# Diagonal token blocks as single fp32 products, and a stream ring of seven pairs

**Trace summary.** How to read it: one execution, slowest core, us unless ns; L and a number is a source line. 1 busy time by engine, 2 the same in 40 slices (tenths; PEclk the granted TensorE clock), 3 DMA queues, 4 the chain that set the end, 5 groups by cost and what they waited for, 6 DMA issues and landing times.

```text
span 646.8 us, 9763 instructions; the slowest of 8 cores (643.1 to 646.8 us)
## 1 busy us (share of the span) xinstructions
PE 587.0 (91%) x4080; PEld 345.4 (53%) x4080; DVE 172.5 (27%) x329; ACT 153.0 (24%) x327; POOL 18.5 (3%) x23
## 2 busy tenths in 40 slices
PE   5589999999999998999999899999999899976674
PEld 2125666666666663454566566666666548721111
DVE  2211333331322337221691413000133430021002
ACT  1111443242442421221211311111344422100010
POOL 1000300000000000000000000000000000000000
PEclk9989999999999998999999999999999999999998
DMA  8999999999999999999999999999999999999994
GB/s 264 338 340 345 339 324 298 313 340 338 336 322 329 335 313 341 276 295 336 339 343 337 340 317 341 338 339 335 335 309 342 343 344 344 320 333 340 342 342 145
DMA packets 29565, 210.12 MB, mean 325 GB/s; under 512 B 3409, under 2 KB 3537, under 8 KB 4305
## 3 DMA queue, kind: packets, MB, share of 16 engines
q1 hardware_dynamic: 29522, 209.50, 97.3%
HBM read 208.96 MB, written 0.52 MB: 324 GB/s over the span
## 4 chain that ended last, share of the span: by engine, by line
PE 73%; DMA 20%; DVE 4%; ACT 1%; issue 1%; SPq 0%; DVEq 0%; ACTq 0%
PE ps L954 30%; DMA raw<-stream 20%; PE ps L1098 7%; PE ps L974 6%; PE ps L1077 5%; PE ps L1032 4%; PE ps L1078 4%; PE ps L1079 4%; PE ps L1034 3%; PE ps L1033 3%; PE ps L988 2%; PE ps L1002 1%; PE ps L1140 1%; PE ps L1149 1%; PE ps L1107 1%
## 5 line engine op out<-in xcount | busy, mean ns | idle before, releaser
L954 PE MATMUL ps<-raw,own 128*64 128x512 f32 x832 | 202.4, 614 | 16.3 <-DMA raw<-stream 14.0
L954 PEld LDWEIGHTS ps<-raw,own 128*64 128x64 f32 x832 | 54.4, 139 | 109.0 <-issue 83.5
L814 ACT ACTIVATE ut<-ps,nw 128x512 f32<-128x512 f32 (+1 forms) x48 | 29.5, 615 | 158.3 <-PE ps L1079 158.3
L1386 DVE SCALAR_TENSOR_TENSOR tr<-ps,nw,tr 128x512 fp32r<-128x512 f32 (+1 forms) x48 | 31.8, 662 | 128.0 <-ACT tr L796 128.0
L1032 PE MATMUL ps<-tile,tr 128*128 128x256 f32 (+3 forms) x160 | 57.9, 362 | 0.0
L974 PEld LDWEIGHTS ps<-raw,q 128*64 128x64 f32 x768 | 43.4, 137 | 22.6 <-issue 22.2
L1077 PE MATMUL ps<-pt_hi,xh 128*128 128x256 f32 (+3 forms) x160 | 53.3, 333 | 0.6 <-DVE mark L1480 0.6
L974 PE MATMUL ps<-raw,q 128*64 128x128 f32 x768 | 51.4, 275 | 1.9 <-DVE tr L1386 1.0
L1098 PE MATMUL ps<-raw,ut 128*64 128x128 f32 x768 | 52.3, 279 | 0.0
L785 ACT ACTIVATE kz<-ps 128x512 f32<-128x512 f32 (+1 forms) x48 | 25.3, 527 | 109.2 <-PE ps L974 109.0
L1078 PE MATMUL ps<-pt_lo,xh 128*128 128x256 f32 (+3 forms) x160 | 50.5, 316 | 0.0
(11 more groups left out here) (177 smaller groups left out, 485.8 us busy)
## 6 DMA issues: line engine op xcount, KB each, us to landing
raw<-stream SPq DMA_DIRECT2D x197, 1024.0 KB, 11.5
raw<-stream SPq DMA_DIRECT2D x2, 512.0 KB, 15.9
ik_raw<-ikw SPq DMA_DIRECT2D x1, 640.0 KB, 22.6
x_again<-own_rows SPq DMA_DIRECT2D x1, 512.0 KB, 3.8
out<-o_rows SPq DMA_DIRECT2D x2, 256.0 KB, 2.0
cst<-consts SPq DMA_DIRECT2D x1, 130.0 KB, 3.9
nw<-norms SPq DMA_DIRECT2D x1, 20.0 KB, 3.7
post_row<-post_w SPq DMA_DIRECT2D x1, 8.0 KB
```

The costliest lines, as they stand in the source:

```text
L814: nc.scalar.activation(dst, src, ACT.Copy, scale=nw[:, col:col + 1]).then_inc(u_ready, 1)
L954: ins = mm(ps[T * par:T * par + T, GROUP_BANKS[p], :], rows[:, k, :], w[:, GC * par:GC * par + GC], start=k == 0, stop=k == units_of(name) ...
L1386: V.scalar_tensor_tensor(out=lo, in0=ps[:, keys_bank(n), 0:columns(m)], scalar=nw[:, col:col + 1], in1=hi.bitcast(F32), op0=ALU.mult, op1= ...
```

**Old kernel.**

| | before |
|---|---|
| time, median of 3 runs | 655.71 us (653.08 to 656.28) |
| the profiled execution's own time | 648.6 us |
| its span (slowest core, 7) | 646.8 us |
| spans of the 8 cores | 643.1 to 646.8 us |
| TensorE busy | 587.0 us, 91% |
| VectorE / ScalarE / GpSimd busy | 172.5 / 153.0 / 18.5 us |
| read from HBM, mean rate of all transfers | 208.96 MB, 325 GB/s |
| DMA queue of the stream | 97.3% of 16 engines' span |
| chain of waits: TensorE / DMA / VectorE | 73% / 20% / 4% |

**Task.**

```
h = rms_norm(x, pre_norm_w);  z = h @ w_in          # one projection for all three branches
o_ret = retention(rq, rk * 128**-0.5, rv)           # 8 heads of 128, decay per head, causal
o_dsa = dsa_attention(aq, ak, av, iq, ik, iw, top_k)  # indexer picks 128 keys per query, causal softmax
y_mem = silu(mg) * memory_cross_attention(mq, mem, mem_norm_w, w_mem_kv)
merged = sigmoid(g_ret)*(y_ret @ w_up_ret) + sigmoid(g_dsa)*(y_dsa @ w_up_dsa) + sigmoid(g_mem)*(y_mem @ w_up_mem)
x + rms_norm(merged @ w_o, post_norm_w)
```

**Change tried.** Three things. (1) In retention and sparse attention, a value step's last token block (block 3, 128 columns), and a score step's diagonal blocks 0 and 3 (128 columns each), are made as one product of unrounded fp32 instead of three fp32r products; the score step of block 3 is then 384 wide with three products and 128 wide with one. ScalarE copies the unrounded parts out (one more instruction for each turned tile, each key step and two rounds of turned weights; GpSimd one more for each x unit), and the index keys' products become 384 wide and one of 128. (2) The rest of x is kept for 768 of 1024 columns; with that room the stream's ring has seven pairs, not six. (3) The table of costs is changed, so the units are dealt anew, and some small steps (turned weights, spread factors) come one or two places later.

```diff
-PAIRS = 6
+PAIRS = 7
-COST = {"T": 0.53, "S": 1.2, "S2": 0.9, "U": 2.15, ...
+COST = {"T": 0.53, "S": 1.15, "S2": 0.75, "U": 2.0, ...
-COPIED, SPLIT_UP, GROUP_READ = 1.1, 2.0, 1.3
+COPIED, SPLIT_UP, GROUP_READ = 1.1, 2.2, 1.3
-CUT = 800
+SPLIT_COLS = 3 * P
+CUT = {"x": 576, "m": 800}
+ROUNDED = {"x": 3 * UNIT // 4, "m": UNIT}
...
-        xl, at_xl = place("xl", [P, 8, UNIT], F32R)
+        at_xl = room(3 * 8192)
+        xl, _ = place("xl", [P, 8, 3 * UNIT // 4], F32R, at=at_xl)
+        xh_whole, _ = place("xh_whole", [P, 8, UNIT], at=at_xh)
+        ml, _ = place("ml", [P, 4, UNIT], F32R, at=at_xl)
...
@@ ScalarE, turned tokens and keys
+                if it[0] == "xt":
+                    nc.scalar.activation(whole[it[1] % TILES][:, :, :], ends(ps[:, MISC, :]), ACT.Copy)
+                    nc.scalar.activation(turned_tile(it)[:, 0, :], ps[:, MISC, 0:SPLIT_COLS], ACT.Copy).then_inc(xt_hi, 1)
+                    return
...
+                src = ps[:, keys_bank(n), 0:columns(m)]
+                if m != M:
+                    nc.scalar.activation(t_whole(n), ends(src), ACT.Copy, scale=nw[:, col:col + 1])
+                    src = src[:, P:]
+                nc.scalar.activation(t_parts(n)[0], src, ACT.Copy, scale=nw[:, col:col + 1]).then_inc(t_hi, 1)
...
@@ score_step
-                    rows = [(q_hi[:, j], q_lo[:, j], scores[...], P * (j + 1),
-                             j > 1 or j == 1 and m == R) for j in ((3, 2), (0, 1))[half]]
+                    own_block = [t_whole(n)[:, e] for e in range(2)], [whole[a % TILES][:, e, :] for e in range(2)]
+                    rows = [(parts[0][:, P * j - P:P * j], parts[1][:, P * j - P:P * j],
+                             scores[:, score_at(m, j):score_at(m, j) + P * min(j + 1, 3)], P * min(j + 1, 3),
+                             j > 1 or j == 1 and m == R) for j in ((3, 2), (1,))[half]]
+                    if half == 1:
+                        mm(scores[:, score_at(m, 0):score_at(m, 0) + P], own_block[0][0], own_block[1][0],
+                           start=False, stop=last, skip_group_check=True)
...
+                if m != M and half == 0:
+                    at = score_at(m, 3) + 3 * P
+                    mm(scores[:, at:at + P], own_block[0][1], own_block[1][1], start=False, stop=last, skip_group_check=True)
@@ value_sums
+                    if m != M and k == BLOCKS - 1:
+                        ins = mm(dst[:, col:], xh_whole[:, i, at:at + P], pt_whole[m][:, :],
+                                 start=False, stop=True, skip_group_check=True)
+                        continue
@@ index_keys
-                        ins = mm(ps[:, MISC, :], iks[:, k, 0:2 * IDX_DIM], tile[:, part, :],
-                                 start=k == 2 * n and part == 0, stop=k == 2 * n + 1 and part == 1)
+                        mm(ps[:, MISC, 0:SPLIT_COLS], iks[:, k, 0:2 * IDX_DIM], tile[:, part, :],
+                           start=k == 2 * n and part == 0, stop=k == 2 * n + 1 and part == 1, skip_group_check=True)
+                    ins = mm(ps[:, MISC, SPLIT_COLS:], iks[:, k, 0:2 * IDX_DIM].bitcast(F32), whole[k % TILES][:, 1, :],
+                             start=False, stop=k == 2 * n + 1, skip_group_check=True)
```

More of the change, by code:

```diff
@@ L75 @@
 PT_ROUNDS = ((0,), (1, 3), (2,))
-PAIRS = 6
+PAIRS = 7
 WOVEN = 3
 LAG, TILES = 3, 5
-COST = {"T": 0.53, "S": 1.2, "S2": 0.9, "U": 2.15, "turn": 0.55, "PT": 0.55, "xt": 0.55, "mt": 0.55, "spread": 0.5, "ik": 1.0,
+COST = {"T": 0.53, "S": 1.15, "S2": 0.75, "U": 2.0, "turn": 0.55, "PT": 0.55, "xt": 0.55, "mt": 0.55, "spread": 0.5, "ik": 1.0,
         "idx": 0.55, "spare": 0.4, "score": 1.1, "iw": 1.0, "iw2": 0.3, "key": 0.97, "val": 0.93}
 MEMORY_COST = {"T": 0.3, "S": 0.45, "S2": 0.4, "U": 0.9}
-READING = {"xt": 2.1, "mt": 2.1, "PT": 2.1, "ik": 1.2, "idx": 1.1, "turn": 1.3, "spread": 2.0, "spare": 1.3, "iw": 0.6,
+READING = {"xt": 2.3, "mt": 2.1, "PT": 2.1, "ik": 1.2, "idx": 1.1, "turn": 1.3, "spread": 2.0, "spare": 1.3, "iw": 0.6,
            "iw2": 0.6, "score": 2.0}
 PROJECTION_COST, UNIT_US, FIRST_LANDED, SHORTEST_FETCH = 0.875, 1.55, 10.7, 7.0
-COPIED, SPLIT_UP, GROUP_READ = 1.1, 2.0, 1.3
+COPIED, SPLIT_UP, GROUP_READ = 1.1, 2.2, 1.3
 MEM_FILLS, KEPT_BACK = 7, 4
@@ L252, in make_schedule @@
     reserve = MEM_FILLS + KEPT_BACK
-    waiting = deque([("ik", 7), None, ("PT", R, 0), ("PT", R, 1), ("PT", R, 2)] +
+    waiting = deque([("ik", 7), None, None, ("PT", R, 0), ("PT", R, 1), ("PT", R, 2)] +
                     [("idx", n) for n in range(8)] + [("score",)])
@@ L344, in make_schedule @@
             emit("scores out")
-        elif s == 2:
             second = len(units)
@@ L362, in make_schedule @@
                     for r in range(3):
-                        after(5 + 2 * r, "PT", A, r)
+                        after(6 + 2 * r, "PT", A, r)
         elif s == 16:
@@ L381, in make_schedule @@
             emit("factors", 0)
-            after(2, "spread", 0)
+            after(4, "spread", 0)
     last_key_step(3 * KT - 1)
@@ L504, in build @@
         xh, at_xh = place("xh", [P, 8, UNIT], F32R)
-        xl, at_xl = place("xl", [P, 8, UNIT], F32R)
+        at_xl = room(3 * 8192)
+        xl, _ = place("xl", [P, 8, 3 * UNIT // 4], F32R, at=at_xl)
+        xh_whole, _ = place("xh_whole", [P, 8, UNIT], at=at_xh)
+        ml, _ = place("ml", [P, 4, UNIT], F32R, at=at_xl)
         tr, at_tr = place("tr", [P, 2, 2, 8 * T], F32R)
+        tr_whole, _ = place("tr_whole", [P, 2, 2 * SPLIT_COLS + 2 * P], at=at_tr)
         ut, _ = place("ut", [P, 2, 8 * T], at=at_tr)
@@ L514, in build @@
         at_idx = room(12288)
-        pt_hi, pt_lo = {}, {}
+        pt_hi, pt_lo, pt_whole = {}, {}, {}
         for m, at, n in ((R, at_ptr, SPAN), (A, at_pta, SPAN), (M, at_ptm, GC)):
@@ L518, in build @@
             pt_lo[m], _ = place(f"pt_lo{m}", [P, n], F32R, at=at + 4 * n)
+            if m != M:
+                pt_whole[m], _ = place(f"pt_whole{m}", [P, P], at=at + 4 * PT_AT[BLOCKS - 1])
         pw, _ = place("pw", [P, SPAN])
@@ L548, in build @@
         tile_at = [room(4096) for _ in range(3)] + [at_sq + 4096, at_pta]
-        tiles = [place(f"tile{n}", [P, 2, SEQ], F32R, at=at)[0] for n, at in enumerate(tile_at)]
+        tiles = [place(f"tile{n}", [P, 2, SPLIT_COLS], F32R, at=at)[0] for n, at in enumerate(tile_at)]
+        whole = [place(f"whole{n}", [P, 2, P], at=at + 8 * SPLIT_COLS)[0] for n, at in enumerate(tile_at)]
+        mem_tiles = [place(f"mem_tile{n}", [P, 2, SEQ], F32R, at=at)[0] for n, at in enumerate(tile_at[:3])]
         twice, ident = cst[:, 0:P], cst[:, P + 4:]
@@ L558, in build @@
         ik_w, _ = place("ik_w", [P, KT, IDX_DIM], at=at_xl + 16384)
-        junk, _ = place("junk", [P, 2, GC], at=at_xl + 24576)
+        junk, _ = place("junk", [P, 2, GC], at=at_xl + 20480)
         iq_s, _ = place("iq_s", [P, 8, 2, T], F32R, at=at_idx)
@@ L610, in split_parts, with ends @@
         def split_parts(u):
-            i = UNITS[u][1]
-            return raw_place(u), xh[:, i, :], xl[:, i, :]
+            what, i = UNITS[u]
+            return raw_place(u), xh[:, i, :], (xl if what == "x" else ml)[:, i, :]
         def turned_tile(it):
-            return tiles[it[1] % (TILES if it[0] == "xt" else 3)]
+            return tiles[it[1] % TILES] if it[0] == "xt" else mem_tiles[it[1] % 3]
+        def ends(tile):
+            return tile.rearrange("p (e n) -> p e n", n=P)[:, 0:4:3, :]
         def last_turn(u):
@@ L636, in t_parts, with t_whole @@
         def t_parts(n):
-            each = columns(KSTEPS[n][0])
+            if KSTEPS[n][0] != M:
+                flat = tr[:, n % 2].rearrange("p h n -> p (h n)")
+                return flat[:, 0:SPLIT_COLS], flat[:, SPLIT_COLS:2 * SPLIT_COLS]
+            each = columns(M)
             return tr[:, n % 2, 0, 0:each], tr[:, n % 2, 1, 0:each]
+        def t_whole(n):
+            return tr_whole[:, n % 2, 2 * SPLIT_COLS:].rearrange("p (e r) -> p e r", e=2)
         def u_psum(s):
@@ L716, in _ @@
                 src, hi, lo = split_parts(u)
+                cut, end = CUT[UNITS[u][0]], ROUNDED[UNITS[u][0]]
                 pool.wait_ge(hi_ready, SPLIT[u] + 1)
-                nc.gpsimd.tensor_tensor(lo[:, CUT:], src[:, CUT:], hi[:, CUT:].bitcast(F32),
-                                        ALU.subtract).then_inc(lo_pool, 1)
+                ins = nc.gpsimd.tensor_tensor(lo[:, cut:end], src[:, cut:end], hi[:, cut:end].bitcast(F32), ALU.subtract)
+                if end < UNIT:
+                    ins = nc.gpsimd.tensor_copy(xh_whole[:, UNITS[u][1], end:], src[:, end:])
+                ins.then_inc(lo_pool, 1)
                 if UNITS[u] == ("x", 1):
@@ L738, in split @@
                 elif what == "m":
-                    act.wait_ge(u_full, 16 + 2 * (i + 1))
-                nc.scalar.activation(hi, src, ACT.Copy).then_inc(hi_ready, 1)
+                    act.wait_ge(u_full, 16 + 4 * (i + 1))
+                end = ROUNDED[what]
```

(33 more changed lines are left out.)

**Effect.** Run time went down by 1.3%.

The changed kernel took 646.69 us (646.49 to 647.21, 4 runs) beside 656.0 us before: ratio 0.9874, 95% interval 0.9841 to 0.9907. Every ratio here is one of mean times of undisturbed executions, while the times are medians, and one of the four behind the 656.0 us was a slow one (711.91 us). On another chip the changed kernel took 645.74 us against 653.9 us, ratio 0.9877 (0.9851 to 0.9902).

The account below looks back on a forecast made before the run. TensorE was taken to bound the kernel from about 60 to 560 us, the stream the end. 7 us from products plus 3 from the seventh pair, less 1 or 2 for dealing, gave about 9 us: 647 us, range 640 to 656.

Parts of the forecast that it names:

- What bounds the kernel: From about 60 to 560 us TensorE is nearly always busy and bounds; near the end it waits for the stream's data.
- The products take 7 us from TensorE: Single fp32 products save 5 us in 32 value steps, 3 to 5 in score steps; index keys return 1 to 2.
- The seventh pair gives 3 us: Stream runs one more pair ahead: 3 us, cashed once at the data-bound end; also covers stalls between 240 and 310 us.
- The dealing costs 1 or 2 us: Imperfect dealing of units and steps over the kernel takes 1 or 2 us off the gain.
- ScalarE's longer way does no harm: Added copies lengthen the way from turned keys to scores by some 0.3 us, but ScalarE is only 24% busy.
- The stream allows 15 to 20 us: All 210 MB at 342 GB/s take 614 us, so the stream allows at most some 15 to 20 us of gain.

**Why the prediction was right in its number and wrong in its parts.**

The prediction said 647 us, 640 to 656, and 0.73 for faster; the kernel took 646.69 us against 656.0 us, ratio 0.9874. The sum came out by luck: two errors, of about 5 us each, cancelled.

The main cause of the gain of about 8 us is that the stream of weights is no longer held up at two places, by two different parts of the change, the second of them a stall of TensorE. Between 60 and 560 us the stream moved 329 GB/s before and 334 after. The one place, from 96 to 130 us, is cured by the ring of seven pairs: with it alone the kernel took 650.57 us against 653.74 us, ratio 0.9948, 3.4 us. The other, from about 260 to 290 us, behind that stall, is cured by the new order of units and steps: added to the products and the ring, it took the ratio from 0.9930 to 0.9877, 3.5 us. By their intervals these two parts can't be told apart in size, and whether the second pays through the stream or through TensorE's own lost time was not set apart. The products alone gave 651.76 us, ratio 0.9975, 1.6 us.

Point by point:

- **What bounds the kernel.** It was said that TensorE bounds the middle and the stream the end. Right as to what waits: between 60 and 560 us TensorE of the kernel before waited only 0.5 us for the stream, and after 560 us 20.9 us (21.5 us after the change). But busy TensorE was not the price: in the changed kernel it is busy for 492.2 of those 500 us, 4.6 us more than before, which means that it gets further in the same time. The stretches at 305 GB/s were the lead to follow, not the busy shares.
- **The products take 7 us from TensorE.** This is the step that failed. The prediction counted 0.15 us saved in each of 32 value steps, 3 to 5 us in the score steps, and 1 to 2 us given back by the index keys. The fp32 product itself was sized right: 0.22 us from start to start, where another plain fp32 instruction follows, for the 0.21 us that had been estimated. What it saves was sized wrong. In a value step the three fp32r products of 128 columns took 0.37 us up to the start of the next, plain fp32, instruction, but the last of their starts lies 0.20 us ahead of it; with the one product it is still 0.31 us to that instruction. So a value step gained 0.07 us by the medians of all 32 (2.065 to 1.995) and not 0.15. A score step gained 0.07 us too (2.46 to 2.39) and not 0.1 to 0.15: its second half, with block 0, got 0.2 us shorter, but its first half got 0.05 us longer and the transposes between the halves 0.09 us, which the sum had at nothing. 32 of each make 4.5 us; the index keys gave back 0.24 us eight times, 1.9 us. About 2.6 us remain, and the products alone measured 1.6 us (0.7 to 2.6).
- **The seventh pair gives 3 us.** The size held, 3.4 us alone, but the place did not. It was to be cashed once at the end, and to cover the stall between 240 and 310 us. With the seventh pair alone that stretch did not improve (297 GB/s from 260 to 310 us, 305 before; on the eight cores 297 to 316, and 305 to 318 before). It improved from 96 to 130 us, from 308 to 327 GB/s, while TensorE was fully busy in both; taken out of the changed kernel, the stretch fell to 300 GB/s and the kernel took 648.89 us. There the stream's queue had been waiting up to 8.4 us for one pair that holds tokens, and it still waits as long with seven. That this wait is what the extra pair bridges is read from the waits and the rates, and not tried by itself.
- **The dealing costs 1 or 2 us.** This step failed as well: the dealing was booked as a loss, for being imperfect, and is a gain of 3.5 us, as large as the ring's. The old order put the first turning of the retention weights right behind the last index keys, in the PSUM bank that VectorE gives free only when it has worked these off. With the products and the ring of seven in the old order, TensorE stood for 3.26 us, and then its granted clock was 0.50 for 6.3 us (in the kernel before, 3.20 us, and the three units behind it took 4.49 us where 2.79 is usual). With four small items moved, that turning first, behind three units, and nothing else of the new order, the wait was 0.53 us, the clock stayed at 1.00, 260 to 310 us ran at 334 GB/s and not 294, and the ratio fell from 0.9930 to 0.9893. The prediction saw the low rate of 260 to 310 us and put it beside the 2.2 us that TensorE stood still within that stretch. Those are two waits for ScalarE (1.35 and 0.88 us), and with the items moved they are still there (1.14 and 0.88 us) at 334 GB/s. The stall that counts lies ahead of the stretch, from 250 to 253 us.
- **ScalarE's longer way does no harm.** Right within 0.4 us. ScalarE went from 153.0 to 162.2 us of work, and TensorE waited 1.4 us in all for the split keys in the changed kernel, 1.0 us before.
- **The stream allows 15 to 20 us.** Too generous, it seems. It was taken from slices at 340 to 344 GB/s, single ones between slower ones. The changed kernel held 334 GB/s from 60 to 560 us with the busy share of the DMA engines at 1.00, and at that rate 210 MB take 629 us, not 614. (The share alone proves nothing: it was 0.99 or 1.00 in the slow stretches at 305 and 308 GB/s too.) TensorE now waits 3.0 us for the stream in the middle, where it waited 0.5. That little is left there for a faster TensorE or a deeper ring is an estimate from these figures; no run tried eight pairs.

**What to carry to other kernels.**

A saving read as the distance between the starts of two instructions includes the way to the next one of another kind; measure the whole step from start to start before multiplying by 32. Where a stream and an engine share the bound, look for the slices in which the stream is below its usual rate and ask of each what stopped it: here one was a slot held too long (a buffer more cures it) and one a stall of the consumer (a buffer more does not). A stall of some 3 us on TensorE can cost twice its length, when the granted clock falls to half behind it (3.26 us and some 3 us more on the slowest core here, and nothing more on two of the eight), so a small item that waits for another engine belongs behind work that is ready. And ask what such a wait is for: here it was not for the data but for a shared PSUM bank that was given free later than its last reader.

**What the runs showed of the hardware.**

- The products of 128 columns in fp32r start only 0.06 to 0.11 us apart (401.69, 401.75, 401.86 us), and a plain fp32 product of the same size takes 0.22 us: three for one is nearly even at this width.
- One stall of 3.26 us was followed by 6.3 us at a granted clock of 0.50; after waits of 0.53 us at the same place it stayed at 1.00. The same stall of 3.2 or 3.3 us on the other cores lowered the clock on five and left it at 1.00 on two.
- In a score step, four transposes took 0.44 us from their start to the next start with plain fp32 products on both sides, and 0.35 us with fp32r products.
- With seven pairs and neither dip, a core's stream ran at 334 GB/s over 500 us, with single slices up to 341; in the kernel before, slices of up to 345 GB/s stood between slower ones.
